# A decoder trunk's expert stage: both tiles' dots ahead of both tiles' sums, in one program block

## What was changed

- Order of a unit: it was u(a), v(a), u(b), v(b); it is now u(a), u(b), v(a), v(b).
- Samples of layer 0: u(s) first as before, then their sums are dealt into the dots of tile a (fractions 0.3 to 0.6). Samples of layer 1: their dots are dealt into the last 0.35 of the sums of tile b, and their sums come last, in banks 4 and 5 where they had 6 and 7.
- Gelu and gate are done as soon as a batch's dots are (`begin_at`); the transpose has a step of its own (`turn_at`), drawn close to the dots' end, or to the sums' begin once the banks are free of the other tile's tokens or sums.
- The four expert windows stand in one block, one after the other on each engine, where each had a block; a stage `after_experts` makes the mixers of a window wait for the additions of the windows before.

```diff
-            phases = [[("u", a, 0.0)], [("v", a, 0.0)], [("u", b, 0.0)], [("v", b, 0.0)]]
+            all_of = lambda which, b, lo=0.0, hi=1.0: (which, b, range(b.n), lo, hi)
+            phases = [[all_of("u", a)], [all_of("u", b)], [all_of("v", a)], [all_of("v", b)]]
             if k == 0:
                 s = sample_batch(0)
-                phases = [[("u", s, 0.0)], [("v", s, 0.0)]] + phases
+                phases = [[all_of("u", s)], [all_of("u", a), all_of("v", s, 0.3, 0.6)]] + phases[1:]
...
-                window(LP.token_mixers(units[k + 1], prompt_room(units[k + 1]), own), [], phases)
+                first = [paced(LP.after_experts(Walked.batches), 1)] if k > 0 else []
+                expert_windows.append(window(first + LP.token_mixers(units[k + 1], prompt_room(units[k + 1]), own), [], phases))
...
-                window([], [(of_sample, 0.0, 0.8)], phases + [[("u", s, 0.0)], [("v", s, 0.0)]])
+                expert_windows.append(window([], [(of_sample, 0.0, 0.8)], phases[:-1] + [[all_of("v", b), all_of("u", s, 0.65, 1.0)], [all_of("v", s)]]))
+        block_of(expert_windows)
...
+                begins = [step for step, row in enumerate(walked) if row == ("v", b, 0)][0]
+                before, other, _ = walked[begins - 1]
+                b.dots_before = 0
+                if begins - b.begin_at <= HEAD:
+                    b.turn_at = b.begin_at + 1
+                elif before == "v" and not other.sample:
+                    b.turn_at = begins + FLUSH_AFTER
+                else:
+                    b.turn_at = begins
+                    b.dots_before = owners[other.of_dot[other.n - 1]][1]
...
-                    if which == "v" and not b.sample:
-                        if t == 2:
+                    for done in batches:
+                        if not done.sample and step == done.turn_at:
                             pe_.wait_ge(gated, 1).then_inc(gated, -1)
-                            if b.turn > 0:
-                                pe_.wait_ge(flushed, b.turn)
-                            pe_.transpose(ps[6][:, 0:P], b.AV, ident).then_inc(weights_turned, 1)
+                            if done.turn > 0:
+                                pe_.wait_ge(flushed, done.turn)
+                            if done.dots_before > 0:
+                                pe_.wait_ge(freed_by_dve, done.dots_before)
+                            pe_.transpose(ps[6][:, 0:P], done.AV, ident).then_inc(weights_turned, 1)
```

More of the change, by code:

```diff
@@ L167 @@
 FLUSH_AFTER = 3
-COPY_AT = 5
-FROM_PSUM = 8
+HEAD = 8
+COPY_AFTER = 2
+PSUM_AFTER = 4
 def build(nc, ins, outs):
@@ L198, in build @@
         dots_done = sem("dots_done")
+        cleared = sem("cleared")
         gelu_done = sem("gelu_done")
@@ L2342, in after_lane, with after_experts, waits, program @@
                 return 1, {"sp": waits(sp_), "pe": waits(pe_), "act": waits(act_), "dve": waits(vec)}
+            def after_experts(batches):
+                def waits(eng):
+                    def program():
+                        eng.wait_ge(added, batches)
+                        yield
+                    return program
+                return 1, {"sp": waits(sp_), "pe": waits(pe_), "act": waits(act_), "dve": waits(vec)}
             def walk(stages, number, name, eng):
@@ L2392, in lane @@
             it.modulate, it.token_mixers, it.walk, it.ps, it.walked = modulate, token_mixers, walk, ps, 0
-            it.sample_norm, it.rows_back, it.after_lane, it.stage_over = sample_norm, rows_back, after_lane, stage_over
+            it.sample_norm, it.rows_back, it.after_lane, it.after_experts, it.stage_over = sample_norm, rows_back, after_lane, after_experts, stage_over
             return it
@@ L2432, in experts @@
             for phase in phases:
-                rows = [(lo + (1 - lo) * (n // 4 + 1) / (b.n // 4), i, n, which, b) for i, (which, b, lo) in enumerate(phase) for n in range(b.n)]
+                rows = [(lo + (hi - lo) * (n // 4 + 1) / (b.n // 4), i, n, which, b) for i, (which, b, rows, lo, hi) in enumerate(phase) for n in rows]
                 walked += [(which, b, n) for _, _, n, which, b in sorted(rows, key=lambda row: row[:3])]
-            batches = [b for phase in phases for which, b, _ in phase if which == "v"]
+            batches = [b for phase in phases for which, b, rows, _, _ in phase if which == "v" and rows[0] == 0]
             for phase in phases:
-                for which, b, _ in phase:
-                    if which == "v":
+                for which, b, rows, _, _ in phase:
+                    if which == "v" or rows[0] > 0:
                         continue
@@ L2451, in experts @@
                 b.of_dot, b.of_row = {}, {}
+            for b in batches:
+                first = [rows for phase in phases for which, other, rows, _, _ in phase if which == "u" and other is b][0]
+                b.ahead = len(first) % b.n
             for k, b in enumerate(batches):
@@ L2454, in experts @@
                 b.AV = AV[b.turn % 2]
+                b.sums = ps[4:6] if last and b.sample else ps[6:8]
             for k, b in enumerate(batches):
@@ L2459, in experts @@
                 (b.of_dot if which == "u" else b.of_row)[n] = at + step
+                if which == "u" and n == b.n - 1:
+                    b.begin_at = step + 1
+                if which == "u" and not b.sample and n == b.ahead + FLUSH_AFTER:
+                    b.copy_at, b.from_psum = step + COPY_AFTER, n + COPY_AFTER + PSUM_AFTER
                 if which == "u":
@@ L2472, in experts @@
                     due.setdefault(step + LAG, []).append((b, n // 4))
+            for b in batches:
+                if b.sample:
+                    continue
+                begins = [step for step, row in enumerate(walked) if row == ("v", b, 0)][0]
[8 more added lines that the diff above has]
+                    b.dots_before = owners[other.of_dot[other.n - 1]][1]
+                own = [step for step, row in enumerate(walked) if row == ("u", b, b.ahead)][0]
+                b.banks_left = number + sum(which == "v" and n == done.n - 1 for which, done, n in walked[:own])
+                others = [done.of_dot[n] for which, done, n in walked[:own] if which == "u" and done is not b and not done.sample]
+                b.dots_left = owners[others[-1]][1] if others else 0
             landed = lambda g: 16 * (g // GR + 1)
@@ L2496, in sp @@
                     which, b, n = at_step(step)
-                    if step == 0:
+                    if which == "v" and n == 0 and not b.sample and b.part == 0:
+                        if b.turn > 1:
+                            sp_.wait_ge(added, b.turn)
                         sp_.dma_start(GP, modulation_rows(b.l, Unit(b.l, [0]), 5 * D, 6 * D)).then_inc(gain_loaded, 16)
@@ L2523, in flush @@
                         c = slice(i * GBLK, (i + 1) * GBLK)
-                        last = vec.tensor_tensor(ACC[0:r, c], ps[6 + i][0:r, :], (ACC if b.sample else GP)[0:r, c], ALU.mult)
+                        last = vec.tensor_tensor(ACC[0:r, c], b.sums[i][0:r, :], (ACC if b.sample else GP)[0:r, c], ALU.mult)
                     last.then_inc(dve_own, 1)
@@ L2541, in dve @@
                         row = G_[g % GR][0:b.parts, :]
-                        if n == FROM_PSUM and b.hp is not None:
+                        if b.hp is not None and n == b.from_psum:
                             vec.wait_ge(tokens_in_psum, 1).then_inc(tokens_in_psum, -1)
-                        h = b.hp if n >= FROM_PSUM and b.hp is not None else b.h
+                        h = b.hp if b.hp is not None and n >= b.from_psum else b.h
                         vec.tensor_tensor_reduce(row, row, h, 1.0, 0.0, ALU.mult, ALU.add, b.AV[0:b.parts, n:n + 1]).then_inc(freed_by_dve, 1)
@@ L2548, in dve @@
                             vec.sem_inc(dots_done, 1)
[L2549 to L2557, removed]
-                            vec.wait_ge(dve_own, 1).then_inc(dve_own, -1)
[L2559 to L2565, removed]
@@ new lines, in dve @@
+                    for done in batches:
+                        if step == done.begin_at + 1:
+                            vec.wait_ge(gelu_done, 1).then_inc(gelu_done, -1)
+                            w = done.AV[0:done.parts, 0:done.n]
+                            vec.tensor_tensor(w, w, done.gate, ALU.mult).then_inc(dve_own, 1)
+                            vec.wait_ge(dve_own, 1).then_inc(dve_own, -1)
+                            if done.sample:
+                                if done.previous is not None:
+                                    vec.wait_ge(freed_by_pe, done.previous.last_by_pe)
+                                vec.memset(DR, 0.0).then_inc(dve_own, 1)
+                                vec.wait_ge(dve_own, 1).then_inc(dve_own, -1)
+                                vec.tensor_reduce(SELECT, ident.rearrange("p (j r) -> p r j", j=4)[:, 0:NB, :], AX, ALU.add).then_inc(dve_own, 1)
```

(83 more changed lines are left out.)

## The computation

```python
def expert_block(args):                      # xk [128, 1024], ik [128, 128], gk [128, 128]
    xk, ik, gk = args
    act = jax.nn.gelu(jnp.einsum('nd,ned->ne', xk, u_tab[ik]), approximate=False)
    return jnp.einsum('ne,ned->nd', (gk * act), v_tab[ik])
...
h2 = rms_norm(x, norm2_g) * (1.0 + sc2) + sh2
x = x + gt2 * peer_ffn(h2, peer_wq, peer_keys, peer_u, peer_v)
```

## Baseline

| what | value |
|---|---|
| time, median of 3 | 4350.94 us (4344.27 to 4359.38) |
| profiled execution, its own time | 4340.62 us |
| its span | 4338.8 us |
| busy: PE, DVE, ACT, POOL | 2595.0, 2509.2, 663.9, 2225.1 us |
| expert gathers | 1056 of each table; the gathers' queue carries 1107.44 MB |
| mean over the span | 316 GB/s |

### Profiler output for the unedited kernel

The page is one execution under the profiler, slowest core; times in us unless marked ns, Lnnn a source line. Parts: engine busy times, 40 slices in busy tenths (PEclk is TensorE's granted clock), DMA queues, the critical chain, the costliest instruction groups (busy, mean ns, idle before and its releaser), DMA issues. The chain is left out here.

```text
span 4338.8 us, 42911 instructions
## 1 busy us (share of the span) xinstructions
PE 2595.0 (60%) x12614; PEld 1464.7 (34%) x12614; DVE 2509.2 (58%) x5542; ACT 663.9 (15%) x1793; POOL 2225.1 (51%) x2244
## 2 busy tenths in 40 slices
PE   6953977747377556384764646685565233545374
PEld 2532564226233542072354305433551011111130
DVE  1228345665942975686288567824957785457502
ACT  1113111011142111112311111142111000000100
POOL 0017400024657656656775565666547655665465
PEclk8975988869669777686987778797787556677566
DMA  6515424748989999999999899999999999999998
GB/s 222 178 59 164 123 86 151 242 123 310 390 335 396 345 387 358 365 403 392 408 363 387 347 350 395 385 397 356 322 354 378 342 343 339 404 382 407 338 346 279
DMA packets 557825, 1372.44 MB, mean 316 GB/s; under 512 B 67034, under 2 KB 258787, under 8 KB 556396
## 3 DMA queue, kind: packets, MB, share of 16 engines
q0 software_dynamic: 306176, 1107.44, 66.6%
q1 hardware_dynamic: 232988, 245.48, 17.0%
q10 hardware_dynamic: 18432, 16.79, 1.1%
HBM read 1357.75 MB, written 11.95 MB: 316 GB/s over the span
## 5 line engine op out<-in xcount | busy, mean ns | idle before, releaser
L2491 POOL DMA_INDIRECT arena<-in_peer_u_dram,arena x1056 | 1041.1, 986 | 1141.2 <-DVE arena L2545 479.8
L2491 POOL DMA_INDIRECT arena<-in_peer_v_dram,arena x1056 | 1036.0, 981 | 585.8 <-issue 264.7
L2545 DVE CUSTOM_DVE_ANT_0 arena<-arena,banks 128x1024 f32<-128x1024 f32 x960 | 1123.6, 1216 | 71.6 <-DMA arena<-in_peer_u_dram,arena 52.0
L2650 PE MATMUL banks<-arena 128*32 128x512 f32 x4096 | 679.0, 796 | 400.5 <-DMA arena<-in_peer_v_dram,arena 387.9
L2650 PEld LDWEIGHTS banks<-arena 128*32 128x32 f32 x4096 | 145.4, 130 | 839.8 <-issue 836.1
L826 PE MATMUL banks<-arena 128*128 128x256 f32 (+1 forms) x1024 | 246.7, 402 | 21.0 <-PEq L816 21.0
L2202 POOL DMA_INDIRECT arena<-in_cache_sb_k_dram,arena x64 | 84.0, 1313 | 332.2 <-POOLq L2195 305.3
L826 PEld LDWEIGHTS banks<-arena 128*128 128x128 f32 x1024 | 204.1, 202 | 64.1 <-issue 33.0
L2545 DVE CUSTOM_DVE_ANT_0 arena<-arena 128x1024 f32<-128x1024 f32 (+1 forms) x96 | 114.6, 1229 | 177.3 <-DMA arena<-in_peer_u_dram,arena 175.1
L653 PE MATMUL banks<-arena 128*9 128x512 f32 x384 | 184.8, 639 | 31.7 <-PEq L651 18.2
L820 PE MATMUL banks<-arena 128*128 128x264 f32 (+1 forms) x768 | 180.6, 397 | 16.9 <-PEq L816 15.4
(11 more groups left out here) (361 smaller groups left out, 3807.6 us busy)
## 6 DMA issues: line engine op xcount, KB each, us to landing
arena<-in_w_in_dram SPq DMA_DIRECT2D x52, 1024.0 KB, 14.9
arena<-in_w_ada_dram SPq DMA_DIRECT2D x24, 2048.0 KB, 10.0
arena<-in_w_out_dram SPq DMA_DIRECT2D x24, 1024.0 KB, 13.4
arena<-in_peer_wq_dram SPq DMA_DIRECT2D x24, 1024.0 KB, 11.8
arena<-in_peer_u_dram,arena POOLq DMA_INDIRECT x1056, 7.8
arena<-in_peer_v_dram,arena POOLq DMA_INDIRECT x1056, 7.1
arena<-in_cache_sb_k_dram SPq DMA_DIRECT2D x128, 128.0 KB
arena<-in_cache_sb_v_dram SPq DMA_DIRECT2D x128, 128.0 KB
```

Source lines behind the costliest of these rows:

```text
L2491: pool_.indirect_dma_start(G_[g % GR][0:b.parts, :], None, tables[0 if which == "u" else 1], bass.IndirectOffsetOnAxis(ap=rows_of, axis=0) ...
L2545: vec.tensor_tensor_reduce(row, row, h, 1.0, 0.0, ALU.mult, ALU.add, b.AV[0:b.parts, n:n + 1]).then_inc(freed_by_dve, 1)
L2650: last = pe_.matmul(ps[6 + i][j * QUAD:(j + 1) * QUAD, :], DR[:, r % NDR, j, :], G_[b.of_row[4 * r + j] % GR][:, i * GBLK:(i + 1) * GBLK], ...
```

## A guess before measuring

The prediction took the expert stages to be bound by the gathers: 79 us won from gaps in them, less 34 us lost to dots of b in new company, net 45 us, giving 4305 us, range 4225 to 4380.

## Measured

New time over old: 1.0074, so slower.

The changed kernel takes 4380.37 us in the median (4369.89 to 4394.95), the kernel before, run beside it, 4346.60 us: a ratio of 1.0074, 95% interval 1.0055 to 1.0093. It is slower by about 32 us, where 45 us of gain had been forecast. The profiled execution took 4384.36 us, its span is 4382.6 us.

The account below looks back on a forecast made before the run.

Parts of the forecast that it names:

- the turns from dots to sums: Turns inside each of four units: half of one gap of 12 to 13 us won per unit, 24 us together.
- the ends of three windows: Window ends, queue share 0.58, 10 us lost at each: three lose their block, 30 us won.
- the last samples' dots and sums: End of the kernel, where these stand alone and a slice moves only 184 GB/s: 25 us won.
- dots of b get new company: Second quarter of each unit, beside other mixers: 25 us lost in the last unit, 3 us in each other, 34 together.
- the way to the other side: Every unit: sums of a beside the delta rule and dots of b each 20 us over, about 4430 us; slower 0.23.
- The last unit: Second quarter: dots of b beside the samples' mixers need about 226 us of VectorE for some 200, 25 us lost.
- The first three units: Dots of b moved to the second quarter: 3 us lost each, as VectorE's third-quarter relief gives most back.
- the first turn would be short: Turn from dots to sums in a unit: short with the other tile's dots between; the second, sums to sums, still waits.

## Afterwards

### Why the prediction was wrong

**The main cause.** The kernel became slower (4380.4 us against 4346.6, ratio 1.0074) because the new order of the tiles costs 1.05%, some 45 us: with all four units put back to dots a, sums a, dots b, sums b, and the rest of the change kept, it took 4325.5 us, ratio 0.9969 (0.9950 to 0.9987). Of the 45 us, 25 lie in the last unit (with that unit alone put back the ratio was 1.0016) and 20 in the first three. The rest of the change wins 0.31%, some 13 us.

**The step that failed.** The prediction added up gaps in the gathers as time won: 24 us at the turns from dots to sums, 30 at the ends of three windows whose block goes, 25 at the last samples' dots and sums, against 34 us lost where dots of b get new company, a net gain of 45. The runs miss this by 77 us. Of these, 42 lie beside the order: window ends and last samples were to win 55 us, and all that the change does beside the order won 13. The other 35 lie in the order: 24 us won against 34 lost was to cost 10, and it cost 45. There the sum had the turns as a gain, which did not come, and nothing for the sums of tile a, which now stand beside the delta rule; it named these only as the way to the other side.

**The last unit: the mechanism right, the size in part by luck.** The prediction held that tile b's dots beside the samples' cached keys would fill VectorE, about 226 us of work for what took some 200, and cost 25 us. They did: the quarter beside the keys went from 225.0 us with VectorE busy 96.8 to 262.2 us with VectorE busy 232.8, and with this unit alone put back 25 us came back. The difference fits, but both of its ends were too low by 25 to 36 us: that quarter took 225.0 us before and not 200, and VectorE was busy 232.8 of 262.2 us after. That neither the queues nor the chain of the keys set the time was shown by taking one operation of VectorE on the keys away, their product with the queries, 16 times 2.29 us: 36 us came off the changed kernel (ratio to the kernel before 0.9990, where it was 1.0074), and next to nothing off the kernel before (ratio 0.9994, 0.9980 to 1.0009). This timeline of the stage in the changed kernel (start, us, engine, line) shows the pace: four dots, the product and the reduction of one half of a sample's keys, four dots again, 9.57 us from product to product, with VectorE never idle for longer than 0.28 us. Four gathers of 1.25 us, the rate of sums alone, need 5.0 us; with the half's eight loads of 128 KB of keys that makes some 7.5 us at the same rate, an estimate, still below 9.57.

```profile
3783.02 2.29 DVE L2312 TENSOR_TENSOR arena<-arena 128x2048 f32<-128x2048 f32 x1
3783.68 2.44 POOL L2528 DMA_INDIRECT arena<-in_peer_u_dram,arena  x1 [0.31 <-issue]
3785.45 2.29 DVE L2315 TENSOR_REDUCE arena<-arena 128x32 f32<-128x2048 f32 x1
3788.02 1.22 DVE L2584 CUSTOM_DVE_ANT_0 arena<-arena,banks 128x1024 f32<-128x1024 f32 x1 [0.28 <-DVEq L2316]
...
3789.52 0.94 POOL L2528 DMA_INDIRECT arena<-in_peer_u_dram,arena  x1 [3.40 <-DVE arena L2584]
...
3792.59 2.29 DVE L2312 TENSOR_TENSOR arena<-arena 128x2048 f32<-128x2048 f32 x1
```

Before, those operations stood beside sums, where the queues' share was 1.01, and VectorE was idle for 128 of 225.0 us.

**The first three units: 9 us forecast, some 20 measured.** The prediction gave them 3 us each, on the ground that VectorE's relief in the third quarter of a unit would give back what the second lost. With the last unit in the old order in both, putting the first three back as well took the ratio from 1.0016 to 0.9969. One trace of each of these two kernels shows where, roughly. In unit 1 the second quarter went from 175.1 us (sums of a beside attention, the gathers at 411 GB/s) to 200.5 (dots of b, VectorE busy 187.5), and the third gave nothing back: it went from 199.8 us to 207.5, since the sums of a stand there beside the delta rule, with TensorE busy 162 us where it was 118 beside attention. In unit 0 the second quarter stayed at 181.4 us and the third grew from 205.0 to 215.6. Only in unit 2 did the relief come, 219.2 to 205.3 us. The sums of b, in the fourth quarter, won 8 us in each, which the prediction did not have. So a pairing that ran at the queues' full rate in unit 1, sums beside attention, was given up for one that does not. How much of the sums' 18 to 34 us in a unit is TensorE's load, how much the turns and how much the mixers' own weights (by rate times length 75.9 MB moved in that stage of unit 1 against 72.0) was not taken apart, and no run took VectorE's work beside the dots away in these units: here the cause is read from the traces and not shown.

**The turns: 24 us forecast, none found in unit 1's trace.** The prediction took half of one gap of 12 to 13 us for each unit. The gap moved instead of closing: in unit 1 the turn from dots of b to sums of a has a stretch of share 0.63 (227 GB/s), that from sums of a to sums of b one of 0.70 (240 GB/s), where before there was one of 0.47. Both stand beside TensorE matmuls of the mixers that fill 21 to 24 of 25 us. The prediction held that with the other tile's dots between, the first turn would be short. The trace reads otherwise. PSUM banks 6 and 7 hold tile b's tokens while its dots run, so the transpose of tile a, which writes to bank 6, waits for the last of them. In unit 1 the first gather of the sums is issued at 2202.7 us, the transpose (L2668) comes at 2221.0, after TensorE had stood idle 4.8 us for a dot, with the mixers' matmuls behind the transpose in its order; the first sums (L2694) stand behind more of those matmuls, until 2230.1:

```profile
2221.01 0.45 PE L2668 MATMUL banks<-arena 128*128 128x128 f32 x1 [4.79 <-DVE arena L2584]
...
2230.12 1.92 PE L2694 MATMUL banks<-arena 128*32 128x512 f32 x16
```

No run took the turns alone, so what they cost is part of the order's 45 us.

**The window ends: 30 us forecast, about 13 measured.** With a block for each window put back, and all else as changed, the ratio was 1.0104 (1.0075 to 1.0134) in place of 1.0074. The mechanism shows: a stretch at a window's end moved 229 GB/s with four blocks and 384 with one. These intervals overlap, so the 13 us are a middle and not shown by the time alone; as they stand they are less than half of the forecast, and as large as all that the change wins beside the order.

**The last samples: 25 us forecast, nothing measured.** With the samples' dots and sums walked apart from the tiles again, the ratio was 1.0089 (1.0060 to 1.0117) in place of 1.0074: 6 us, not told from nothing. Dots of the samples dealt into the sums of tile b made those 226.4 us long, where in the kernel before, apart, the two took 198.8 and 22.0: the gathers are paid for where they stand. The last samples' sums, behind which nothing can hide, took 40.3 us before and 41.5 after, because the dots dealt in end only with the last sums of b, so Gelu, gate and diagonals of the samples follow them as before.

**A right term in a wrong sum.** The forecast took each dip of the queues' share as time that the change would win. Of the 79 us of dips, 13 are found, beside the order; what the turns gave or took stands within the 45 us that the order lost, where 34 had been set against it. The route to the other side that the prediction named, sums of a beside the delta rule and dots of b each running 20 us over in every unit, came true by half: sums of a ran 18 to 34 us over in the first three units, but dots of b ran over in the last unit alone. The Trainium skill's Perfetto Trace Analysis, in the section Identifying the Most-Contended Engine, tells one to judge DMA by HBM utilization instead of occupancy, which 16 DMA engines make misleading. The trace agrees: the last unit's second quarter had a share of 0.97 at 346 GB/s with VectorE as the limit, and 1.01 at 385 GB/s once the product was gone.

### To carry to other kernels

When stages are dealt beside each other, set up the pairs: for each stage and the mixer beside it, add the busy time of the engine that both use, and compare it with the queues' time for the stage. Exchanging two stages is worth the sum over all pairs, so a pairing that now runs at the queues' full rate is something to lose, and one unit need not tell what another does: by one pair of traces the same exchange cost 25 us in one unit here and won 18 in another. A dip in the queues' share counts as a gain only when the wait that causes it is gone in the new order, and work moved from the end into an earlier stage that is bound by the same queues is paid for there.

### What was not expected of the hardware

An indirect gather's issue on GpSimd takes 0.94 us, but 2.44 us when it begins while VectorE runs the fp32 product of two operands in SBUF (the timeline of the last unit's second quarter in the changed kernel, at 3783.68 us). All 15 that begin there during such a product end 0.80 to 0.81 us after it. Beside the reduction (14 issues in the trace of the kernel before), or a dot with its tokens in PSUM, the issue stays at 0.94. The Trainium skill's SBUF — State Buffer, in the section SBUF: two separate sides, tells that the port pair that VectorE and GpSimd share is an exclusive lock, which a VectorE operation with two inputs in SBUF takes against a GpSimd operation that reads SBUF. As the waits read it did not set the time here: in that quarter GpSimd's issues took 149.0 us of 262.2, and it waited another 91.3 us for dots to give buffers back. Taking the product away removed the product's time and the longer issues together, so no run parts the two.
